# First feed-forward product in two rounded parts per operand

**Profile.** The page is one execution under the profiler, slowest core; times in us unless marked ns, Lnnn a source line. Parts: engine busy times, 40 slices in busy tenths (PEclk is TensorE's granted clock), DMA queues, the critical chain, the costliest instruction groups (busy, mean ns, idle before and its releaser), DMA issues.

```text
span 393.1 us, 8701 instructions; the slowest of 8 cores (391.3 to 393.1 us)
## 1 busy us (share of the span) xinstructions
PE 384.3 (98%) x3107; PEld 375.6 (96%) x3107; DVE 152.2 (39%) x368; ACT 90.1 (23%) x211; POOL 62.9 (16%) x131
## 2 busy tenths in 40 slices
PE   6999999999999999999999999999999999999994
PEld 6999999999999988999999978999999999999994
DVE  2262988619926476333433256133111110100102
ACT  2021013333344482021011451311111112000002
POOL 0004784012000000133420000022222221000000
PEclk9899999999999999999999999999999999999998
DMA  7999999999999399798996999089999999960001
GB/s 204 328 332 331 326 324 329 333 333 331 324 347 319 106 300 334 248 281 283 267 336 217 292 281 324 4 258 282 321 332 341 343 324 312 332 223 2 0 2 57
DMA packets 28888, 103.81 MB, mean 264 GB/s; under 512 B 3472, under 2 KB 3984, under 8 KB 28464
## 3 DMA queue, kind: packets, MB, share of 16 engines
q1 hardware_dynamic: 28416, 103.00, 81.1%
q10 hardware_dynamic: 432, 0.27, 0.2%
HBM read 102.23 MB, written 1.03 MB: 263 GB/s over the span
## 4 chain that ended last, share of the span: by engine, by line
PE 97%; DMA 1%; issue 0%; ACT 0%; DVE 0%; SPq 0%; POOLq 0%; DVEq 0%; ACTq 0%
PE ps L467 53%; PE ps L749 15%; PE ps L622 8%; PE ps L598 4%; PE ps L496 4%; PE ps L582 4%; PE ps L599 2%; PE ps L583 2%; DMA ring<-first 1%; PE ps L634 1%; PE ps L710 1%; PE ps L660 1%; PE ps L472 1%; PE ps L737 0%; PE ps L694 0%
## 5 line engine op out<-in xcount | busy, mean ns | idle before, releaser
L467 PE MATMUL ps<-h,ring 128*128 128x136 f32 (+2 forms) x640 | 76.8, 280 | 0.0
L467 PEld LDWEIGHTS ps<-h,ring 128*128 128x128 f32 x640 | 75.8, 189 | 0.2
L467 PE MATMUL ps<-h,extra 128*128 128x136 f32 (+1 forms) x384 | 45.6, 278 | 0.0
L467 PEld LDWEIGHTS ps<-h,extra 128*128 128x128 f32 x384 | 45.1, 189 | 0.0
L1038 DVE SCALAR_TENSOR_TENSOR conv<-d_ext,cols_s,conv 128x166 f32<-128x166 f32 x120 | 42.9, 430 | 0.0
L749 PE MATMUL ps<-big,ring 128*128 128x136 f32 x320 | 37.7, 279 | 0.0
L749 PEld LDWEIGHTS ps<-big,ring 128*128 128x128 f32 x320 | 37.4, 190 | 0.0
L467 PE MATMUL ps<-x_in,extra 128*128 128x136 f32 x256 | 30.1, 278 | 0.0
L467 PE MATMUL ps<-x_in,ring 128*128 128x136 f32 x256 | 30.0, 278 | 0.0
L467 PEld LDWEIGHTS ps<-x_in,extra 128*128 128x128 f32 x256 | 29.9, 189 | 0.0
L622 PE MATMUL ps<-branch,ring 128*128 128x136 f32 x256 | 29.8, 279 | 0.0
(11 more groups left out here) (205 smaller groups left out, 447.2 us busy)
## 6 DMA issues: line engine op xcount, KB each, us to landing
ring<-weights SPq DMA_DIRECT2D x126, 512.0 KB, 12.4
extra<-weights SPq DMA_DIRECT2D x52, 512.0 KB, 16.0
ring<-first SPq DMA_DIRECT2D x5, 512.0 KB, 9.6
big<-mem SPq DMA_DIRECT2D x1, 1024.0 KB, 19.9
k_cache_s<-k_cache SPq DMA_DIRECT2D x1, 1024.0 KB, 9.9
v_cache_s<-v_cache SPq DMA_DIRECT2D x1, 1024.0 KB, 12.3
x_in<-x SPq DMA_DIRECT2D x2, 332.0 KB, 5.8
mats_s<-mats SPq DMA_DIRECT2D x1, 608.0 KB, 20.0
```

Of the source, the lines that this page charges most:

```text
L467: ins = mm(bank((n, i))[:, 0:width], w[:, k, :], rhs(k), start=k == 0, stop=k == KT - 1)
```

**Old kernel.**

- time, median of 3: 395.09 us (393.83 to 395.83)
- profiled execution: span, slowest core (4): 393.1 us
- spans of the 8 cores: 391.3 to 393.1 us
- mean granted TensorE clock of core 4: 0.993
- TensorE busy: 384.3 us (98%)
- VectorE busy: 152.2 us (39%)
- ScalarE busy: 90.1 us (23%)
- GpSimd busy: 62.9 us (16%)
- chain that ended last: TensorE 97%, of the span 53% at L467 (the units)
- moved by DMA: 103.81 MB, mean 264 GB/s
- first to last matmul of the first feed-forward product: starts at 267.1 to 326.5 us

**Task.**

```python
def sq_relu_mlp(h, w1, w2):
    return jnp.square(jax.nn.relu(h @ w1)) @ w2

x = x + sq_relu_mlp(rmsnorm(x, P['norm_ffn_g'][l]), P['w_ff1'][l], P['w_ff2'][l])
# D_MODEL = 1024, w_ff1: 1024 x 4096, w_ff2: 4096 x 1024
```

**Modification.** The first product is computed from rounded pairs. ScalarE rounds each panel into one of five slots (`up_hi`), VectorE subtracts it from the panel in place (`low`), and writes the gained input as a high and a low part. TensorE makes, for each block, one float32r pass of 272 columns (high weights, both input parts) and one of 136 (low weights, high input part). VectorE adds the two halves of the bank, ScalarE applies Relu in SBUF, and GpSimd squares and scales. The load of the last gain waits for the last unit of the first product, since its place lies over the slots.

```diff
+HI_SLOTS = 5
...
+    up_hi = nc.alloc_sbuf_tensor_at("up_hi", [P, HI_SLOTS, KT * P], F32R, offset=place["wide"])
+    up_in = nc.alloc_sbuf_tensor_at("up_in", [P, KT, 2, T], F32R, offset=place["branch"])
...
         @block.sync
...
-                    sp.wait_ge(*is_done(("o", KT - 1)))
-                    sp.dma_start(gain_f, gain_d).then_inc(gain_in, 16)
+            sp.wait_ge(*is_done(("f1", FT - 1)))
+            sp.dma_start(gain_f, gain_d).then_inc(gain_in, 16)
...
         @block.tensor
...
+            def up_unit(n):
+                free(("f1", n))
+                pe.wait_ge(up_hi_ready, n + 1)
+                pe.wait_ge(up_lo_ready, n + 1)
+                out = bank(("f1", n))
+                hi, lo = (w.rearrange("p (k c) -> p k c", k=KT) for w in (up_hi[:, n % HI_SLOTS, :], low(("f1", n))))
+                both = out[:, 0:2 * T].rearrange("p (s t) -> p s t", s=2)
+                for k in range(KT):
+                    if n == 0:
+                        pe.wait_ge(gained, KT + k + 1)
+                    mm(both, hi[:, k, :], up_in[:, k, :, :], start=k == 0, stop=False)
+                    ins = mm(out[:, 0:T], lo[:, k, :], up_in[:, k, 0, :], start=False, stop=k == KT - 1)
+                ins.then_inc(unit_done, 1)
             for n in range(FT):
-                unit("f1", n, gained_x2 if n == 0 else lambda k: x3[:, k, :], T)
+                up_unit(n)
                 if n == 0:
                     mean_squares(AUX0, x2_part).then_inc(x2_sum, 1)
...
         @block.scalar
...
+            def up_high(n):
+                act.wait_ge(*has_come(("f1", n)))
+                act.wait_ge(*is_done(("f1", n - HI_SLOTS) if n >= HI_SLOTS else ("o", KT - 1)))
+                f(up_hi[:, n % HI_SLOTS, :], raw(("f1", n)), ACT.Copy).then_inc(up_hi_ready, 1)
+            for n in range(HI_SLOTS):
+                up_high(n)
             for m in range(KT):
                 square(("xo", m), x2, m, x2_sq)
             for n in range(FT):
-                out(("f1", n), hidden[:, n, :], T, ACT.Relu)
+                act.wait_ge(*is_out(("f1", n)))
+                f(hidden[:, n, :], hidden[:, n, :], ACT.Relu).then_inc(hidden_pos, 1)
+                if n + HI_SLOTS < FT:
+                    up_high(n + HI_SLOTS)
...
         @block.vector
...
+            def up_low(n):
+                dve.wait_ge(up_hi_ready, n + 1)
+                v.tensor_tensor(low(("f1", n)), raw(("f1", n)), up_hi[:, n % HI_SLOTS, :].bitcast(F32),
+                                ALU.subtract).then_inc(up_lo_ready, 1)
+            def up_input(m):
+                dve.wait_ge(*is_out(("xo", m)))
+                v.tensor_scalar(up_in[:, m, 0, :], x2[:, m, :], col("norm_ffn_g", m), None, ALU.mult).then_inc(up_in_hi, 1)
+                dve.wait_ge(up_in_hi, m + 1)
+                v.scalar_tensor_tensor(out=up_in[:, m, 1, :], in0=x2[:, m, :], scalar=col("norm_ffn_g", m),
+                                       in1=up_in[:, m, 0, :].bitcast(F32), op0=ALU.mult,
+                                       op1=ALU.subtract).then_inc(gained, 1)
             for m in range(KT):
+                if m < HI_SLOTS:
+                    up_low(m)
                 residual(("xo", m), x2, x1, m)
-                gain(x3, x2, m, "norm_ffn_g", ("xo", m))
+                up_input(m)
...
             for n in range(FT):
-                tile = hidden[:, n, :]
-                dve.wait_ge(*is_out(("f1", n)))
-                v.tensor_tensor(tile, tile, tile, ALU.mult).then_inc(hidden_ready, 1)
+                dve.wait_ge(*is_done(("f1", n)))
+                v.tensor_reduce(hidden[:, n, :], bank(("f1", n))[:, 0:2 * T].rearrange("p (s t) -> p t s", s=2), AX_X,
+                                ALU.add).then_inc(out_sem(("f1", n)), 1)
+                if n + HI_SLOTS < FT:
+                    up_low(n + HI_SLOTS)
...
         @block.gpsimd
...
             for n in range(FT):
+                pool.wait_ge(hidden_pos, n + 1)
+                g_.tensor_tensor(hidden[:, n, :], hidden[:, n, :], hidden[:, n, :], ALU.mult).then_inc(hidden_ready, 1)
                 pool.wait_ge(hidden_ready, n + 1)
                 g_.tensor_tensor(hidden[:, n, :], hidden[:, n, :], inv_ms, ALU.mult).then_inc(hid_scaled, 1)
```

More of the change, by code:

```diff
@@ L185, in sem @@
         return ctx.enter_context(nc.semaphore(name))
-    ring = sb("ring", [P, RING, 2 * KT * P])
     x, h, squares = sb("x_in", [P, KT, TX]), sb("h", [P, KT, TX]), sb("squares", [P, KT + 1, TX])
@@ L210, in placed @@
         return nc.alloc_sbuf_tensor_at(name, shape, dt, offset=place[name])
+    ring_at = place_end[0] - 4 * RING * 2 * KT * P
+    ring = nc.alloc_sbuf_tensor_at("ring", [P, RING, 2 * KT * P], F32, offset=ring_at)
+    ring_lo = nc.alloc_sbuf_tensor_at("ring_lo", [P, RING, 2 * KT * P], F32R, offset=ring_at)
     mem_pair = placed("mem_pair", [P, 2, KT, N_MEM], F32R)
@@ L226, in build_program @@
     extra = [nc.alloc_sbuf_tensor_at(f"extra{i}", [P, 2 * KT * P], F32, offset=at) for i, at in enumerate(extra_at)]
+    extra_lo = [nc.alloc_sbuf_tensor_at(f"extra_lo{i}", [P, 2 * KT * P], F32R, offset=at) for i, at in enumerate(extra_at)]
+    up_hi = nc.alloc_sbuf_tensor_at("up_hi", [P, HI_SLOTS, KT * P], F32R, offset=place["wide"])
+    up_in = nc.alloc_sbuf_tensor_at("up_in", [P, KT, 2, T], F32R, offset=place["branch"])
     apart = (place["branch"] - place["wide"]) // 4
@@ L308, in build_program @@
     x2_sq, x2_sum, ms_ready, hid_scaled = sem("x2_sq"), sem("x2_sum"), sem("ms_ready"), sem("hid_scaled")
-    hidden_ready = sem("hidden_ready")
+    hidden_ready, hidden_pos = sem("hidden_ready"), sem("hidden_pos")
+    up_hi_ready, up_lo_ready, up_in_hi = sem("up_hi_ready"), sem("up_lo_ready"), sem("up_in_hi")
     x3_turned, x3_sq, x3_bias, x3_std, y_rstd, y_left, y_ready = (sem(n) for n in (
@@ L338, in raw, with low @@
         return home(at // 2)[:, (at % 2) * KT * P:(at % 2 + 1) * KT * P]
+    def low(panel):
+        at = PANEL_OF[panel]
+        h = HOME_OF[at // 2]
+        whole = ring_lo[:, h, :] if h < RING else extra_lo[h - RING][:, :]
+        return whole[:, (at % 2) * KT * P:(at % 2 + 1) * KT * P]
     def has_come(panel):
@@ L721, in _ @@
                 unit("xo", m, attended if m == 0 else lambda k: att[:, k, :], T)
-            def gained_x2(k):
-                pe.wait_ge(gained, KT + k + 1)
-                return x3[:, k, :]
+            def up_unit(n):
[11 more added lines that the diff above has]
+                ins.then_inc(unit_done, 1)
             for n in range(FT):
-                unit("f1", n, gained_x2 if n == 0 else lambda k: x3[:, k, :], T)
+                up_unit(n)
                 if n == 0:
```

**Forecast.** The prediction took the mutual waiting of VectorE and ScalarE in the first feed-forward product as the bound, in place of TensorE. It summed 395.1 + 30 + 1.5 to about 426.5 us, range 421 to 432.

**Outcome.** Run time went up by 11.3%.

| | before | after |
|---|---|---|
| time, median | 395.46 us | 440.14 us |
| ratio after / before | | 1.1135 (1.1091 to 1.1179) |
| profiled span, slowest core | 393.1 us | 438.3 us |
| mean granted clock of that core | 0.993 | 0.983 |
| first product, first to last matmul start | 267.1 to 326.5 us | 268.7 to 358.2 us |

What follows compares the result with a forecast made beforehand.

Steps and rivals of the forecast that it cites:

- the ring: First feed-forward product: VectorE and ScalarE wait for each other each unit, 3.1 us a turn, 27 turns, 84 us.
- The ring starts at 271.0 us and ends at 355, the last unit at 356.6: First product: starts once VectorE has the statistics; last unit adds 1.6 us; stage end moves from 326.8, +30 us.
- Sum: Whole kernel: 395.1 us before, plus 30 for the first product and 1.5 for the clock, about 426.5 us.
- the clock may fall: Start of the second product: TensorE idling half the time before it may lower the clock, costing 1 to 2 us.
- TensorE's own work shrinks by 12 us, 185 ns a block: First product: priced by columns, 408 of 768, a unit takes 1.5 us and TensorE alone 48 us.
- If the rounding did not wait for the Relu, 386 us: Rival, first product: VectorE's 1.7 us a unit bounds, stage about 51 us; chance of a faster kernel 0.03.

Runs made afterwards that it cites:

- the last two experiments: The changed kernel unedited, and that kernel with the gain load issued earlier and rounding ahead of the Relu, on one chip: ratios 1.1132 and 1.0040.
- the first four: Changed kernel with earlier gain load, 451.7 us; plus rounding before Relu, 423.3; plus low pass of 64 columns, 425.2; kernel before with late gain load, 449.7.

**Why the prediction was right on the ring and missed the time.**

The main cause of the slowdown (395.5 to 440.1 us) is the order of two programs. VectorE reduces unit n, ScalarE applies Relu to it and only then rounds the panel of unit n+5, VectorE waits for that rounding to subtract, and reaches the reduction of n+1 last. That ring takes 3.04 us a unit where the float32 unit took 1.87, and makes the first product 89.6 us in place of 59.6: 30.0 us. With the gain load already issued in time, moving the rounding ahead of the Relu, and nothing else, took 28.4 us off the time. The second cause is the load of the last gain, moved to the end of SyncE's order: 13.6 us on the slowest core. With both undone the kernel measured 1.004 (1.002 to 1.006) of the kernel before.

- *The ring (rounding, subtraction, reduction and Relu of one turn each waiting for the one before), 3.1 us a turn, 27 turns, +30 us.* The mechanism is right, and the turn is 3.04 us. The subtraction was taken as 1.22 us and is 1.23 to 1.27, the rounding as 1.06 and is 1.04, the reduction as 0.44 and is 0.43. That the total came out at exactly 30.0 us is partly luck, as the next step shows.
- *The ring starts at 271.0 us and ends at 355, the last unit at 356.6.* It starts at 273.6 us, 2.6 us late. Of that 1.6 us are the later start of the product on this core, which the change does not cause. The other 1.0 us is the change's: VectorE's first reduction comes 4.9 us behind the product's first matmul, where its first record came 3.9 us behind, and VectorE writes the last part of the two-part input 2.3 us behind that matmul, where it finished the single input 1.0 us behind. The ring then takes 82.6 us, not 84, and the last unit 2.1, not 1.6: it ends at 356.2 and the second product starts at 358.3. Taken from the first matmul, these small errors cancel.
- *Sum: what follows the first product was carried over unchanged, apart from 1.5 us for the clock.* This is the step that failed: the wait for the gain was put at nothing, and it cost 13.6 us. The change also moves the gain load behind all weight panels; the last of them wait for places that units of the second product free. SyncE issued it at 375.4 us though it was allowed at 358, it landed 8.2 us later, VectorE could not take out the first unit, and TensorE stood still for 10.9 us at the transpose of that unit. With that load alone moved late in the kernel before, the ratio was 1.037 and TensorE stopped for 12.4 us; with it issued at once in the changed kernel, the second product took 66.5 us in place of 80.0. The two terms of the change, 30.0 and 13.6 us, and the 1.6 us between the cores make the 45.2 us between the spans. By the medians of the eight cores the first product grows by 30.1 us and the rest by 14.2. The wait was in the diff and should have been followed to who waits for it. It has two ends: VectorE waits ahead of the first residual, although it reads the gain first at 417.6 us, 34 us after the landing. Whether a later wait alone would have removed the stop was not tried.
- *TensorE idles half the time in the ring, so the clock may fall and cost 1 to 2 us.* The size was near by luck, the place was not: the granted clock stayed at 1.00 in the ring (62.2 us busy of 85), and its mean was 0.58 in the stop behind the late gain, which made the next unit 2.4 us longer.
- *TensorE's own work shrinks by 12 us, 185 ns a block.* Wrong: 237 ns, against 233 for the float32 block. I scaled the key product's 345 ns by columns; its passes have 512 and 256, and start 0.23 and 0.12 us before the next one. By columns the pass of the high weights (272) would be about 0.123 us and the pass of the low weights (136) about 0.061, both estimates from those figures. The low pass is the term that was too small. TensorE's weight loads after the change (start us, duration us): the load of the low weights (L753) starts 0.11 us behind that of the high ones (L752), and the next block's 0.13 us behind that:

```profile
301.38 0.19 PEld L752 LDWEIGHTS ps<-up_in,up_hi 128*128 128x128 f32 x1
301.49 0.19 PEld L753 LDWEIGHTS ps<-up_in,ring_lo 128*128 128x128 f32 x1
301.62 0.19 PEld L752 LDWEIGHTS ps<-up_in,up_hi 128*128 128x128 f32 x1
```

  With the low pass cut to 64 columns, both intervals and the block stayed as they were. So the low pass costs an interval of weight loads and not its columns; the loads were not varied by themselves, nor were the 272 columns, whose 0.13 us is near what columns give. The Trainium skill, "TensorE: Matmul & The Clock Gate", section on LDWEIGHTS, puts a load at its columns divided by 1.2, an estimate of 107 ns for 128 columns; this trace has 108 ns as the median from the load of the high weights to that of the low ones. The float32 block is another case. In the kernel before, at granted clock 1.00, float32 matmuls of 166, 152 and 138 columns run back to back:

```profile
23.11 4.68 PE L467 MATMUL ps<-wide,ring 128*128 128x166 f32 x32
27.63 8.43 PE L467 MATMUL ps<-h,ring 128*128 128x152 f32 x64
35.90 15.15 PE L467 MATMUL ps<-h,extra 128*128 128x138 f32 x128
```

  From one start to the next that is 0.141, 0.129 and 0.117 us a record (two records a matmul), and 0.116 at 136 columns: there the columns set the price. The Trainium skill, "Perfetto Trace Analysis", section "Identifying the Most-Contended Engine", says to judge TensorE's headroom by the share of peak arithmetic or the busy share of weight loads, and not by matmul busy time. The second measure would have told nothing here. Weight loads are busy for 8.10 of 8.10 us beside the matmuls of 152 columns too, because each record of a load lasts 0.19 us and the next starts 0.13 us after it. The error in TensorE's price was hidden by the ring and cost only 0.4 us on the last unit.
- *If the rounding did not wait for the Relu, 386 us.* With the rounding moved ahead of the Relu and the gain load issued in time, the kernel took about 397.5 us: the ring opens as said, but TensorE's 1.9 us a unit bounds and not VectorE's 1.7.

**What to carry to other kernels.**

Where two engines pass work to and fro with slots between them, write one turn of both programs in order and follow it round: slots ahead of the consumer do not help if each engine reaches its next producing step only through the other's last one. Follow every moved wait and load in a diff to the last engine that needs it, in the issuing queue's program order and not by the wait alone: an allowed load behind blocked ones is as late as they are. Before dropping columns from matmuls, find a pass of about the new width and type in the trace and look at the interval to the next one: here a low pass of 136 or of 64 columns held 0.11 us, while float32 passes of 136 to 166 columns followed their columns. A busy share of weight loads near 100% does not tell the two apart.

**What the runs showed of the hardware that was not expected.**

- A float32r low pass of 136 columns, and of 64, left the period of a block unchanged at 0.237 to 0.24 us, while 512 and 256 columns took 345 ns a block. A float32 record took 0.116 us at 136 columns, 0.129 at 152 and 0.141 at 166.
- GpSimd's product of 136 columns took 0.47 us in the changed kernel, where it starts 0.35 us ahead of VectorE's subtraction of two SBUF tensors (305.53 and 305.88 us), and 1.39 us in the kernel that rounds first, where it starts inside that subtraction. The two were not varied by themselves. GpSimd's and VectorE's timeline in the kernel that rounds first:

```profile
300.02 0.41 POOL L1411 TENSOR_TENSOR big<-big 128x136 f32<-128x136 f32 x1
300.57 1.40 POOL L1413 TENSOR_TENSOR big<-big,mrstd 128x136 f32<-128x136 f32 x1
301.93 0.41 POOL L1411 TENSOR_TENSOR big<-big 128x136 f32<-128x136 f32 x1
```

```profile
300.40 1.23 DVE L1254 TENSOR_TENSOR extra_lo<-extra,up_hi 128x1024 fp32r<-128x1024 f32 x1 [0.33 <-ACT up_hi L941]
301.54 0.43 DVE L1280 TENSOR_REDUCE big<-ps 128x136 f32<-128x272 f32 x1
```

  The product ends only after the subtraction does (301.63), and GpSimd is busy 48.4 of 55 us: with the ring open it is the busiest engine after TensorE.
- Chips differed by more than most edits: the kernel before took 395.5 us in the runs of the result, 396.4 us beside the last two experiments and 433.1 us on the chip of the first four. There the kernel with the late gain load, whose first product is in float32, had a granted clock of 0.81 to 0.88 in it, and the rounded kernels had 1.00 in theirs, and the one that rounds first was at 0.976 (0.972 to 0.979) of the kernel before. Why the clock differs was not tried.
